# Eight cores, two-layer mLSTM and pooling network: k and v loads from ScalarE's queue, the residual into idle buffers, other casts and means order

**Trace summary.** The page is one execution under the profiler, slowest core; times in us unless marked ns, Lnnn a source line. Parts: engine busy times, 40 slices in busy tenths (PEclk is TensorE's granted clock), DMA queues, the critical chain, the costliest instruction groups (busy, mean ns, idle before and its releaser), DMA issues.

```text
span 3972.3 us, 63655 instructions; the slowest of 8 cores (3881.8 to 3972.3 us)
## 1 busy us (share of the span) xinstructions
PE 3284.6 (83%) x17404; PEld 1624.2 (41%) x17724; DVE 1707.5 (43%) x3176; ACT 1275.5 (32%) x2520; POOL 882.4 (22%) x824
## 2 busy tenths in 40 slices
PE   7857753379788787979889798889999999999997
PEld 4424321234343343434334346644444444444443
DVE  3425532325244453525344254253544536355354
ACT  6224422233223223232322333232322324233242
POOL 3331212412122221223122121111221112112111
PEclk9978876689899898989978899999999999999999
DMA  7698999965766775666666557454535455353543
GB/s 234 185 230 183 179 173 209 181 193 179 169 202 165 219 195 185 174 201 195 147 219 185 175 162 218 155 190 148 178 122 202 151 173 171 132 193 123 180 160 105
DMA packets 198099, 708.93 MB, mean 178 GB/s; under 512 B 22928, under 2 KB 31504, under 8 KB 151184
## 3 DMA queue, kind: packets, MB, share of 16 engines
q1 hardware_dynamic: 196624, 702.74, 61.5%
q10 hardware_dynamic: 1152, 2.10, 0.1%
HBM read 600.22 MB, written 104.53 MB: 177 GB/s over the span
## 4 chain that ended last, share of the span: by engine, by line
PE 60%; DMA 20%; DVE 7%; issue 5%; ACT 4%; SPq 2%; POOL 2%; DVEq 0%; ACTq 0%; POOLq 0%
PE ps L658 44%; PE ps L702 9%; DMA wscr<-sb 7%; DMA hscr<-sb 5%; PE ps L660 3%; DMA sb<-xT 2%; DMA sb<-kscr 2%; DVE sb L1552 1%; DMA cscr<-sb 1%; DMA sb<-wslab 1%; DMA sb<-wscr 1%; DVE sb L1614 1%; DMA sb<-x 1%; POOL sb L1714 1%; DVE sb L1602 1%
## 5 line engine op out<-in xcount | busy, mean ns | idle before, releaser
L658 PE MATMUL ps<-sb 128*128 128x512 bf16 x9906 | 2318.2, 392 | 164.1 <-DVE sb L1564 37.9
L658 PEld LDWEIGHTS ps<-sb 128*128 128x128 bf16 x10140 | 1006.3, 100 | 1392.5 <-issue 350.2
L1576 DVE TENSOR_SCALAR sb<-ps 128x512 f32<-128x512 f32 (+1 forms) x512 | 351.7, 691 | 744.3 <-PE ps L658 690.9
L1214 ACT ACTIVATE sb<-sb 128x512 bf16<-128x512 f32 (+1 forms) x512 | 320.0, 629 | 643.6 <-DVE sb L1576 642.2
L1172 ACT ACTIVATE sb<-sb 128x512 f32<-128x512 f32 (+2 forms) x343 | 211.2, 618 | 968.9 <-DVE sb L1590 627.3
L702 PE MATMUL ps<-sb 128*128 128x512 bf16 (+2 forms) x2534 | 508.8, 352 | 9.5 <-DVE sb L1588 3.3
L1772 POOL TENSOR_TENSOR sb<-sb 128x512 f32<-128x512 f32 (+2 forms) x196 | 246.6, 1258 | 542.0 <-ACT sb L1172 539.4
L702 PEld LDWEIGHTS ps<-sb 128*128 128x128 bf16 x2608 | 227.8, 101 | 267.2 <-issue 52.5
L1714 POOL CAST sb<-sb 128x1024 bf16<-128x1024 f32 x152 | 160.7, 1057 | 764.3 <-DMA wscr<-sb 759.2
L1588 DVE TENSOR_TENSOR sb<-ps,sb 128x512 f32<-128x512 f32 (+1 forms) x128 | 88.6, 692 | 533.2 <-PE ps L658 444.9
L1769 POOL TENSOR_TENSOR sb<-sb 128x512 f32<-128x512 f32 (+2 forms) x49 | 61.4, 1253 | 832.8 <-ACT sb L1172 832.8
(11 more groups left out here) (183 smaller groups left out, 2616.9 us busy)
## 6 DMA issues: line engine op xcount, KB each, us to landing
sb<-wscr SPq DMA_DIRECT2D x364, 1024.0 KB, 5.9
sb<-wslab SPq DMA_DIRECT2D x180, 512.0 KB, 7.8
wscr<-sb SPq DMA_DIRECT2D x180, 256.0 KB, 6.9
sb<-x SPq DMA_DIRECT2D x64, 512.0 KB, 5.0
sb<-xT SPq DMA_DIRECT2D x112, 256.0 KB, 9.3
sb<-hscr SPq DMA_DIRECT2D x64, 256.0 KB, 5.8
out<-sb SPq DMA_DIRECT2D x64, 256.0 KB, 3.3
hscr<-sb SPq DMA_DIRECT2D x56, 256.0 KB, 7.0
```

The lines of the kernel that those rows point to most:

```text
L658: return pe.matmul(PS[0:M, b, 0:T], lhsT=lhsT, rhs=rhs[:, 0:T], start=start, stop=stop)
L1214: act.activation(h1T[m][:, 0:T], rt[n % 2][:, 0:T], AF.Square).then_inc(act_sb.tick(("h1", l, b, m), ("rt", n)))
L1576: dve.tensor_scalar(wide(rt[n % 2], T), of(key), 0.0, None, ALU.max).then_inc(dve_free.tick(key))
```

**Timings so far.**

- time, median of 3 runs: 3965.52 us
- profiled execution, its own time: 3973.91 us
- its span, slowest core (core 4): 3972.3 us
- spans of the eight cores: 3881.8 to 3972.3 us
- TensorE matmul busy: 3284.6 us, 83%
- VectorE, ScalarE, GpSimd busy: 43%, 32%, 22%
- q1, the queue of SyncE's transfers: 702.74 MB, 61.5% of the 16 DMA engines' span

**Reference program.**

```python
h = x
for i in range(2):
    xn = rmsnorm(h, norm_mix[i])
    h = h + (mlstm_mixer(xn, ...) if i == 0 else pool_mixer(xn, ...))
    h = h + sqrelu_mlp(rmsnorm(h, norm_mlp[i]), mlp_w1[i], mlp_w2[i])      # 1024 -> 4096 -> 1024
    gate = sigmoid(rmsnorm(h, norm_ple[i]) @ ple_gate_w[i] + ple_gate_b[i])
    h = h + gate * (p[i] @ ple_w[i])                                       # the embedding
return rmsnorm(h, norm_final)
# mlstm_mixer: q, k, v, o and gates from xn; a forward and a backward scan with 4 heads in
#   chunks of 128 tokens, summed, normed per head, times sigmoid(o), then @ w_out
# pool_mixer: u = xn @ w_in; means of u over windows of 2, 4, 8, 16 tokens minus u;
#   a 256x256 product in each of 4 groups, scale, @ w_out
```

**Patch.**

- k, v and the chunk's state (kscr, vscr, cscr) are loaded by DMAs that ScalarE issues, in two steps: kl(c + 2) as soon as the chunk's key buffer is free, vl(c + 1) after the S step of chunk c. They were one step of SyncE's.
- The residual x of block i > 0 is loaded into buffers of the MLP's hidden layer (h1T) after w2 of the block before, instead of into hbuf after hbuf's store. VectorE's sum in wout waits for that store.
- The 32 casts spread over the A steps are 16; the others go before the mixer of block 0 and into the blocks. GpSimd's part of a cast is one step later in PLAN.
- The first x loads, their casts to bf16 (xl, xm) and the first slab loads move into the first pass, and the last gate steps among the q and o tiles.
- In layer 0, GpSimd does the embedding's sum into hbuf instead of VectorE.
- The pooled means of block b + 1 come between the embedding tiles of block b, all copied by ScalarE (half were copied by VectorE).

```diff
     for f in range(8):
-        P += [("A", f)] + after.get(f, []) + cast(4)
+        P += [("A", f)] + after.get(f, []) + cast(2)
...
+    P += [("ring0",)] + [("xl", 0, c) for c in range(8)]
+    early = [[("xm", 0, c)] for c in range(8)]
     P += states(1)
...
             P += cast(1)
+            if j > 2 and early:
+                P += early.pop(0)
...
-    P += [("kvst", before), ("mixinit",), ("ring0",)]
-    P += [("xl", 0, c) for c in range(8)] + [("xr", 0, m) for m in range(8)]
-    P += [("xm", 0, c) for c in range(8)]
-    P += [("Gc", 8)] + states(2) + [("Gt", 8)]
+    P += [("kvst", before), ("mixinit",)]
+    P += [("xr", 0, m) for m in range(8)]
+    qo0 = qo(0)
+    tail = [[("Gc", 8)], states(1) + cast(1), [("Gt", 8)] + states(1) + cast(1), [("Gb", 8)] + states(1) + cast(1)]
...
-    tail += [[("fwd",)]] + [[("kv", 0)], [("wm", 0)]]
+    tail += [[("fwd",), ("kl", 0), ("vl", 0), ("kl", 1)], [("wm", 0)]]
     P += spread(qo0, tail)
-    P += cast(5)
+    P += cast(8)
...
         if ch + 1 < n:
-            out[-1] += [("kv", c + 1), ("wm", c + 1)]
+            out[-1] += [("vl", c + 1), ("wm", c + 1)]
...
+            if ch + 2 < n:
+                out[-1] += [("kl", c + 2)]
...
-        P += spread(qo(i + 1), [[("kv", 4 * i + 4)], [("wm", 4 * i + 4)]] + [cast(1) for _ in range(4)])
+        P += spread(qo(i + 1), [[("kl", 4 * i + 4), ("vl", 4 * i + 4), ("kl", 4 * i + 5)], [("wm", 4 * i + 4)]] + [cast(1) for _ in range(6)])
...
-        for m in range(8):
-            moved.setdefault(min(m + 1, 7), []).append(("xr", i + 1, m))
+        moved[-1] = [("xr", i + 1, m) for m in range(8)] + moved.get(-1, [])
...
-    P = [("mean", b, m) for m in range(8)]
+    P = []
...
+    moved = {m: [("mean", b + 1, m)] for m in range(8)} if b + 1 < NBLK else {}
+    return P + spread(ple_tiles(1, b, (), moved), [])
...
+            def kl(c):
...
+                    act.wait_ge(*psum_full.at(("dn", c - 2)))
+                act.wait_ge(*k_out[c % 8].at(("k", c)))
+                act.dma_start(out=kb[c % 2], in_=kscr[c]).then_inc(k_in[c % 2].tick(("k", c)), 16)
+
+            def vl(c):
+                if c >= 2:
+                    act.wait_ge(*psum_full.at(("O", c - 2, 1, 1)))
+                act.wait_ge(*v_out[c % 8].at(("v", c)))
+                act.dma_start(out=vb[c % 2], in_=vscr[c]).then_inc(v_in[c % 2].tick(("v", c)), 16)
...
-                dve.tensor_tensor(wide(hbuf[:, m, :], T), of(("wout", i, m)), wide(hbuf[:, m, :], T), ALU.add
+                if i > 0:
+                    dve.wait_ge(*h_out[m].at(("h", i - 1, m)))
+                dve.tensor_tensor(wide(hbuf[:, m, :], T), of(("wout", i, m)), wide(xr_buf(i, m), T), ALU.add
...
             def cast(n):
-                k = n - 2
+                k = n - 3
...
+                pool.wait_ge(*dve_free.at(("pw", l, b, m)))
+                pool.tensor_tensor(hbuf[:, m, 0:T], hbuf[:, m, 0:T], rd[m % 2][:, 0:T], ALU.add).then_inc(pool_sb.tick(("h3", l, b, m)))
...
-                    sp.wait_ge(*h_out[m].at(("h", i - 1, m)))
-                sp.dma_start(out=hbuf[:, m, 0:T], in_=xT[:, m, i * 512:i * 512 + T]).then_inc(xr_in[m].tick(("xr", i, m)), 16)
+                    sp.wait_ge(*psum_full.at(("w2", 0, i - 1, 7)))
+                sp.dma_start(out=xr_buf(i, m)[:, 0:T], in_=xT[:, m, i * 512:i * 512 + T]).then_inc(xr_in[m].tick(("xr", i, m)), 16)
```

More of the change, by code:

```diff
@@ L159, in plan @@
         for idx, c in enumerate(groups[j]):
-            P += [("J2a", c, n)]
-            if j > 2 and idx < 2:
+            late = j > 2
+            P += [("J2a", c, n)] + ([("Gt", j - 1)] if late and idx == 1 else [])
+            P += [("J2b", c, n)] + X(n + 2) + [("kvst", before)]
+            if late and idx < 2:
                 P += [("Gc", j - 1)] if idx == 0 else [("Gb", j - 1)]
-            P += [("J2b", c, n)] + X(n + 2) + [("kvst", before)]
             before = c
             n += 1
-            if j > 2 and idx == 0:
-                P += [("Gt", j - 1)]
-            if j > 2 and idx == 1:
+            if late and idx == 2:
                 ready += groups[j - 1]
@@ L171, in plan @@
             P += cast(1)
+            if j > 2 and early:
+                P += early.pop(0)
         P += [("Gs", j)]
-    P += [("kvst", before), ("mixinit",), ("ring0",)]
-    P += [("xl", 0, c) for c in range(8)] + [("xr", 0, m) for m in range(8)]
-    P += [("xm", 0, c) for c in range(8)]
-    P += [("Gc", 8)] + states(2) + [("Gt", 8)]
+    P += [("kvst", before), ("mixinit",)]
+    P += [("xr", 0, m) for m in range(8)]
+    qo0 = qo(0)
+    tail = [[("Gc", 8)], states(1) + cast(1), [("Gt", 8)] + states(1) + cast(1), [("Gb", 8)] + states(1) + cast(1)]
     ready += groups[8]
-    qo0 = qo(0)
-    tail = [[("Gb", 8)]]
     while ready or weighted:
         tail += [states(1) + cast(1)]
-    tail += [[("fwd",)]] + [[("kv", 0)], [("wm", 0)]]
+    tail += [[("fwd",), ("kl", 0), ("vl", 0), ("kl", 1)], [("wm", 0)]]
     P += spread(qo0, tail)
-    P += cast(5)
-    for g in mixer(0):
+    P += cast(8)
+    for k, g in enumerate(mixer(0)):
         P += g + cast(1)
-    P += [("xl", 1, c) for c in range(8)]
+        if k == 8:
+            P += [("xl", 1, c) for c in range(8)]
     for i in range(NBLK):
@@ L217, in mixer @@
         out.append([("OF", c)])
+        if ch + 1 < n:
+            out.append([("K", c + 1)])
         if c < NOWN - 1:
             out.append([("DC", c)])
-        if ch + 1 < n:
-            out.append([("K", c + 1), ("kw", c + 1)])
+            if ch + 1 < n:
+                out[-1] += [("kw", c + 1)]
+            if ch + 2 < n:
+                out[-1] += [("kl", c + 2)]
         out.append([("OB", c), ("HN", i, c)])
@@ L285, in l0 @@
         P += spread(w1[10:], fill) + spread(w2, fuse + a_tiles(1))
+        moved = {m: [("mean", 0, m)] for m in range(8)}
     return P + spread(ple_tiles(0, i, mixed, moved), [])
@@ L323, in l1 @@
         P += [s for g in a_tiles(b + 2) for s in g]
-    return P + spread(ple_tiles(1, b), [])
+    moved = {m: [("mean", b + 1, m)] for m in range(8)} if b + 1 < NBLK else {}
+    return P + spread(ple_tiles(1, b, (), moved), [])
 def build(known):
@@ L531, in build @@
         h1_off = top[0] - 32 * 1056
-        x0 = [at_off(xf_off + 2048 * i, 512, F32) for i in range(6)]
+        xrs = [at_off(h1_off + 2112 * i, TW, F32) for i in range(8)]
         xst = [at_off(h1_off + 1056 * (20 + 2 * i), TW, F32) for i in range(6)]
@@ L599, in xs_buf, with xr_buf @@
             if i == 0:
-                return x0[c % 6]
+                return hL[0][:, c, :]
             return xs[c] if c < 2 else xst[c - 2]
+        def xr_buf(i, m):
+            return hbuf[:, m, :] if i == 0 else xrs[m]
         def xf_slot(n):
@@ L1126, in o @@
                      src=PS[0:nt, tile_at[("o", i, j, ch)][0], :], scale=rc[0:nt, c:c + 1])
+            def kl(c):
+                if c < 2:
+                    act.wait_ge(*psum_full.at(("A", 7)))
+                    act.wait_ge(*pool_sb.at(("xm", 0, 7)))
+                else:
+                    act.wait_ge(*psum_full.at(("dn", c - 2)))
[6 more added lines that the diff above has]
+                act.dma_start(out=vb[c % 2], in_=vscr[c]).then_inc(v_in[c % 2].tick(("v", c)), 16)
+                act.wait_ge(*c_out[c % 2].at(("c", c)))
+                act.dma_start(out=Cb[c % 2], in_=cscr[c]).then_inc(c_in[c % 2].tick(("c", c)), 16)
             def K(c):
@@ L1275, in mean @@
             def mean(b, m):
[L1276 to L1282, removed]
+                if b == 0:
+                    act.wait_ge(*pool_sb.at("casts"))
+                    act.wait_ge(*cast_out[m // 2 % 2].at(last_cast(m // 2 % 2)))
+                evac(("mean", b, m), yT[m], AF.Copy)
+            steps = dict(X=X, J1=J1, J2a=J2a, J2b=J2b, G1s=G1s, G1n=G1w, A=A, Cst=Cst, Gs=Gs, Gb=Gb, ST=ST, fwd=fwd, q=q, o=o, kl=kl, vl=vl, K=K, OF=OF, HN=HN,
                          HT=HT, wout=wout, nsum=nsum, w1=w1, w2=w2, pg=pg, pw=pw_, fuse=fuse, an=an, ncol=ncol, pi=pi, mean=mean,
@@ L1587, in w2 @@
                 dve.wait_ge(*act_sb.at(("rv",) + sums_of("mlp", l, b)))
+                if n - 2 in added:
+                    dve.wait_ge(*pool_sb.at(added[n - 2]))
                 dve.tensor_tensor(wide(rd[n % 2], T), of(key), wide(rv, T), ALU.mult).then_inc(dve_free.tick(key))
@@ L1611, in pw_ @@
                 dve.wait_ge(*act_sb.at(("gt", l, b, m)))
+                if l == 0 and n - 2 in added:
+                    dve.wait_ge(*pool_sb.at(added[n - 2]))
                 dve.tensor_tensor(wide(rd[n % 2], T), of(key), wide(gt[m % 3], T), ALU.mult).then_inc(dve_free.tick(key))
+                if l == 0:
+                    added[n] = ("h3", l, b, m)
+                    return
                 dve.wait_ge(*dve_free.at(key))
                 dve.tensor_tensor(h[:, m, 0:T], h[:, m, 0:T], rd[n % 2][:, 0:T], ALU.add).then_inc(dve_sb.tick(("h3", l, b, m)))
+            added = {}
             def an(b, c):
@@ L1630, in pi @@
```

(20 more changed lines are left out.)

**Forecast.** TensorE, busy for 83% of the span, was taken as the bound, so only its waits could go. The terms summed to about 155 us, 3965 to 3810 us; as queues hand waits on, 3820 us was likeliest, range 3735 to 3910 us.

**After the run.** Run time went down by 4.4%.

The changed kernel took 3785.89 us (median of 4 runs) where the kernel before took 3963.7 us beside it: a ratio of 0.9557, 95% interval 0.9526 to 0.9588, so 178 us or 4.4% faster. The forecast was 3820 us, and the time lies in its range. The profiled execution has a span of 3779.4 us on its slowest core, which is core 2 (3948.5 us there before), and the mean of the eight cores' spans fell from 3936.9 to 3738.8 us, by 198.1 us. Some of these 198 us belong to the profiled execution of before and not to the change: in 18 other executions of that kernel the mean span was 3900 to 3931 us. In which stage the surplus lies is not known.

What follows compares the result with a forecast made beforehand.

Steps and rivals of the forecast that it cites:

- The turn from the first pass to layer 0: Between first pass and layer 0, TensorE waits 114 us for k, x casts and a slab; somewhat under half goes: 50 us.
- k in layer 0: In layer 0's blocks TensorE waits 87.7 us for k; an own queue and earlier load take two thirds: 60 us.
- The residual: In layer 0, without hbuf's store and reload holding up VectorE's sum, 25 to 30 of TensorE's 37.9 us wait go.
- GpSimd's sum: In layer 0, slower than VectorE's, but GpSimd is busy for 22% and nothing of TensorE's waits for it soon.
- The means in layer 1: In layer 1 group products wait 48.2 us for VectorE and ScalarE; means placed between embedding tiles gain 20 us.
- The way to slower: In block 0, 16 moved casts in a row on slab loads cost 128 us, only 45 us gained: 4050 us; chance 0.06.

**Why the prediction was right, and where a step of it missed.**

The change made the kernel 178 us faster (3963.7 to 3785.9 us), mainly because of two places in the order of the work: how many weight casts stand ahead of the x tiles in the first pass (with 32 there instead of 16 the kernel took 3829.4 us and the first pass 56.1 us more), and where layer 0 asks for k (with the old place and all else alike, layer 0 took 89.4 us more, and the mean of the cores' spans grew by 67.4 us).

**The forecast as a whole.** It was 3820 us and faster, from a sum of 155 us of which 145 were kept; 178 us were measured. Direction, size and what bounds the kernel (TensorE, which gains mainly what it waits) held. But the sum is near in part by luck: its term for the start of layer 0 was far too large, its term for k too small, and the first pass, where 65 us were gained, stood in it with nothing of its own.

**The turn from the first pass to layer 0, forecast at 50 us: this is the step that failed.** It took three waits of TensorE there (114 us: k, the first x casts, a slab) and counted somewhat under half of them, on the ground that the change moves 16 casts out of the pass and loads x and the first slabs earlier. From the last x transpose to the first store of hbuf at the end of block 0, a stretch that holds all three, 17.0 us were gained (442.3 to 425.3 us, mean of the cores), and up to the end of block 0's mixer none (212.3 and 215.8 us). The waits for x casts went (29.5 us in the mean) and those for k fell from 38.4 to 23.5 us, but others took their place: the wait for VectorE's norm of the heads grew from 31.3 to 52.1 us, that for a key product on GpSimd from 8.8 to 14.8 us, and those of the last state steps from 10.6 to 18.3 us.

The gain was earlier, in a stretch that the prediction did not read: the first pass became 65.0 us shorter. Before, 32 weight casts were spread over the A steps, GpSimd waited for each quarter's store to land (87.3 us in 20 times from 215 to 345 us), and the x tiles' casts stood behind them in the same engine, with their tile long asked for, so TensorE waited 51.5 us at once and its granted clock was 0.68 in that stretch, between its levels of 1.2 and 2.4 GHz. With the casts there put back to 32, the first pass took 56.1 us of its gain back and the kernel took 3829.4 us. "The transfers stay and the DMA engines are nearly full" was true (0.94 and 0.95 of the DMA engines' time from 215 to 300 us) and still gave the wrong answer: not the amount of transfers counted but whose turn it was in a queue. With GpSimd's part of a cast one step earlier again (and its sum on VectorE) the first pass lost 33.2 us. The two losses are together more than the 65 us gained, so they overlap: the spacing of load, cast and store within the queue is a part of the same gain.

**k in layer 0, forecast at 60 us: right place, too small.** The reason given was a queue that carries only these loads, and a load a chunk earlier. The runs tell them apart. The same loads issued by SyncE at their new places cost nothing that the times show (ratio 0.9572 beside 0.9557; 10.8 us in layer 0). The old places, with everything else alike, cost 89.4 us in layer 0 and 67.4 us in the mean span. The earlier place did most of it (with the key transposes ahead of the state product, which was not tried apart), and the queue little: 4 to 11 us alone, and with the residual back in hbuf 11 us in layer 0 and 28 us in the mean span. TensorE's waits for k in layer 0 fell by 78 us with the queue of their own (101.4 to 23.5 us), but its waits for weight slabs rose by 42 us (7.1 to 49.3 us) and those for the heads' norm by 21 us. By the Trainium skill, "DMA: Bandwidth & Descriptors", section "Issuing engines are not separate DMA queues", transfers from different issuing engines run on the same 16 DMA engines and interleave, and issuing from several saves only sequencer time. The stage's 10.8 us agree with this; the waits do not show it by themselves, as in SyncE's queue the load for k also stood behind that engine's other waits.

**The residual, forecast at 25 to 30 us: near.** Put back into hbuf, layer 0 was 22.9 us longer in the profile and the mean span 13.7 us over three executions, while the slowest core's time showed nothing (ratio 0.957). The reason held only in part. The wait of VectorE did not go but changed its name, from 97.1 us for the reload of x to 99.3 us for hbuf's store, on the same core. TensorE's waits for the residual sum and the gains behind it fell only from 58.6 us before to 49.7 us (mean of the cores). What was freed is SyncE: with the residual in hbuf it waits 162.2 us for that store in layer 0. That this made the 14 to 23 us is likely but not shown. The prediction also misread two lines: the residual sum is L1564 itself, where it called L1588 the sum (that is w2's product) and L1564 the gains (they are L1557).

**GpSimd's sum, forecast at nothing.** The ground was that GpSimd is little busy and nothing of TensorE's waits for it soon. TensorE did wait for a key product on GpSimd, 27.5 us in layer 0 of the kernel before, and in the changed one the mean of this wait is 54.3 us beside 34.0 us. That the sum made it is not shown: with the sum on VectorE again and the casts' step put back, this wait was longer still (67 to 86 us on four cores, 47 to 63 us there in the changed kernel).

**Where layer 0's time came from.** From block 0's first residual sum to the last store of hbuf 100.3 us were gained, or some 119 us without the means that moved in. Undoing the loads and the residual cost 113.4 us there, and undoing GpSimd's sum and the casts' later step 12.1 us (on four cores), together near the 119 us. The prediction counted only waits. On a core with complete records 74.2 of 101.4 us from the first key transpose to the last store of hbuf were less waiting and 27.2 us were faster matmuls, as the granted clock rose from 0.89 to 0.91. The Trainium skill, "TensorE: Matmul & The Clock Gate", section "What's actually happening", says that TensorE is at half rate when it has been idle and at full rate when busy; the trace agrees, with 0.68 in the stretch of the long wait and 0.84 in the same stretch without it. Removing waits therefore pays a little more than the waits.

**The means in layer 1, forecast at 20 us: right.** The waits at their matmul fell from 48.2 to 11.1 us. Layer 1 became 36.3 us shorter, but block 0's means moved into layer 0; with the means alone back in a row the mean span grew by 16.0 us in the profiled execution and by 28.1 us over three, and the ratio went from 0.9557 to 0.9646.

**The way to slower.** The moved casts were to cost block 0 some 128 us. Layer 0 took the same time with the 16 casts in the first pass and without them (1858.8 and 1857.3 us). They found room between the MLP tiles, where SyncE waited for GpSimd's casts (401.6 us in 56 times, 950 to 2300 us) but TensorE was fed from a ring of four slabs.

**What to carry to other kernels.**

When work of one kind (here weight casts, each held up by its own store) shares an in-order queue with work that the bound engine needs next, count what stands ahead in the queue, not the bytes: 16 casts moved out of the way gave 56 us at the same DMA load. Before giving loads a queue of their own, try asking for them earlier: here the place was worth 67 to 89 us and the queue 4 to 28. And judge a removed wait by a stage's length, not by its row, as waits come back under another name: 112.8 us of waits for k stood again in a kernel whose time was no longer. The ends of a stage must lie at the same work in both kernels: measured to the first key transpose the start of layer 0 gained 18.5 us, and measured to the end of that mixer nothing.

**What the runs showed of the hardware.**

- The same VectorE sum of 128x512 f32 took 693 ns in layer 0 and 1205 ns in layer 1 of the kernel before (medians of 64), and 1204 ns in layer 1 of the changed one. What slows it there was not tried. The sum of layer 0 that moved to GpSimd takes 1271 ns there.
- A removed wait also speeds up the matmuls beside it: in layer 0 the granted clock rose by 0.02 and 27.2 us of 1587.3 us of matmul time went, while the count of matmuls stayed (8706 and 8729).
